# Output projection beside the last mixing iteration: three product banks in place of two

**Profiler page.** The page is one execution under the profiler, slowest core; times in us unless marked ns, Lnnn a source line. Parts: engine busy times, 40 slices in busy tenths (PEclk is TensorE's granted clock), DMA queues, the critical chain, the costliest instruction groups (busy, mean ns, idle before and its releaser), DMA issues.

```text
span 1164.1 us, 17414 instructions; the slowest of 8 cores (1155.2 to 1164.1 us)
## 1 busy us (share of the span) xinstructions
PE 995.9 (86%) x5121; PEld 487.8 (42%) x5220; DVE 698.1 (60%) x1235; ACT 347.6 (30%) x587; POOL 315.8 (27%) x267
## 2 busy tenths in 40 slices
PE   3968677777988986789999998899999998999857
PEld 1534333333534443334445444344454453444433
DVE  0278758778577777688964346453443444676665
ACT  1545444525456463331211111011111111322322
POOL 5425342302443222023244002212012000333334
PEclk9989889989999999899999999899999999999989
DMA  9715252519453452367666201515014000233333
GB/s 295 246 23 154 87 212 73 177 28 209 115 139 88 125 157 83 73 152 166 173 151 209 81 1 51 167 43 176 1 25 143 1 10 9 53 85 95 96 95 96
DMA packets 94588, 126.95 MB, mean 109 GB/s; under 512 B 57632, under 2 KB 63136, under 8 KB 94496
## 3 DMA queue, kind: packets, MB, share of 16 engines
q1 hardware_dynamic: 40608, 112.45, 30.9%
q10 hardware_dynamic: 53888, 13.38, 7.3%
HBM read 94.61 MB, written 17.83 MB: 97 GB/s over the span
## 4 chain that ended last, share of the span: by engine, by line
PE 54%; DVE 18%; issue 8%; ACT 6%; DMA 6%; POOL 4%; ACTq 2%; DVEq 1%; SPq 0%; POOLq 0%
PE psb L1526 12%; PE psb L1517 11%; PE psb L1540 11%; PE psb L552 8%; PE psb L1494 5%; DVE R L1751 2%; DVE st L1686 2%; DMA stage<-w_out 2%; DVE R L1702 2%; POOL rs L1804 2%; ACTq L1618 2%; PE psb L610 2%; ACT hb L1609 2%; DVE Z L982 1%; DMA stage<-wl 1%
## 5 line engine op out<-in xcount | busy, mean ns | idle before, releaser
L1540 PE MATMUL psb<-wds,actb 128*128 128x512 bf16 x729 | 180.2, 384 | 20.8 <-DVE R L1751 11.3
L1740 DVE TENSOR_TENSOR actb<-sgt,psb 128x512 bf16<-128x512 f32 (+2 forms) x110 | 66.7, 606 | 214.0 <-PE psb L1526 175.4
L1517 PE MATMUL psb<-hT,wgs 128*128 128x512 bf16 (+2 forms) x864 | 181.0, 350 | 6.2 <-ACT sgt L1633 5.2
L1526 PE MATMUL psb<-hT,wus 128*128 128x512 bf16 (+2 forms) x870 | 180.0, 349 | 3.2 <-DVE R L1675 2.6
L1633 ACT ACTIVATE sgt<-psb 128x512 f32<-128x512 f32 (+2 forms) x110 | 58.7, 533 | 369.6 <-PE psb L1517 340.0
L1751 DVE TENSOR_TENSOR R<-psb,R 128x512 f32<-128x512 f32 x204 | 136.9, 687 | 38.6 <-PE psb L1540 31.2
L1517 PEld LDWEIGHTS psb<-hT,wgs 128*128 128x128 bf16 x880 | 86.4, 99 | 90.0 <-issue 10.8
L1804 POOL TENSOR_TENSOR rs<-t2a,cm 128x1 f32<-128x1 f32 x34 | 44.2, 1300 | 285.7 <-DVE t2a L1691 285.7
L1526 PEld LDWEIGHTS psb<-hT,wus 128*128 128x128 bf16 x880 | 86.5, 98 | 80.0 <-issue 5.6
L552 PE MATMUL psb<-R,wA 128*128 128x512 bf16 x371 | 95.9, 407 | 25.8 <-POOL wA L231 19.6
L1540 PEld LDWEIGHTS psb<-wds,actb 128*128 128x128 bf16 x748 | 72.7, 99 | 107.6 <-issue 30.8
(11 more groups left out here) (177 smaller groups left out, 1317.5 us busy)
## 6 DMA issues: line engine op xcount, KB each, us to landing
stage<-wl SPq DMA_DIRECT2D x22, 512.0 KB, 5.2
stage<-wd SPq DMA_DIRECT2D x22, 512.0 KB, 5.3
stage<-wg SPq DMA_DIRECT2D x20, 512.0 KB, 5.1
stage<-wu SPq DMA_DIRECT2D x20, 512.0 KB, 5.4
xsl<-xp SPq DMA_DIRECT2D x16, 512.0 KB, 5.4
yp<-R SPq DMA_DIRECT2D x16, 512.0 KB, 2.9
stage<-xT SPq DMA_DIRECT2D x12, 512.0 KB, 6.6
R<-wl SPq DMA_DIRECT2D x10, 512.0 KB, 8.4
```

What stands on the lines that cost most here:

```text
L1517: r = e.matmul(ps[B_G][:, 0:n], lhsT=wgs[G % 2][:, k, hs(c)], rhs=hT[:, k, t0:t0 + n], start=(k == 0), stop=(k == 7))
L1526: r = e.matmul(ps[bank][:, 0:n], lhsT=wus[G % 2][:, k, hs(c)], rhs=hT[:, k, t0:t0 + n], start=(k == 0), stop=(k == 7))
L1540: r = e.matmul(ps[B_D[q]][:], lhsT=actb[(G * NB + b) % 2][:, c, hs(t - BTILES[b][0])], rhs=wds[G % 2][:, c, half(q)], start=(c == 0), stop ...
L1740: e.tensor_tensor(out=actb[(G * NB + b) % 2][:, c, 0:n], in0=sgt[m % 2][:, 0:n], in1=ps[u_bank(G, m)][:, 0:n], op=ALU.mult).then_inc(s["ac ...
```

**Starting point.**

| what | value |
| --- | --- |
| median of 3 runs | 1170.61 us (1168.83 to 1172.01) |
| profiled execution, its own time | 1165.68 us |
| span of its slowest core (4) | 1164.1 us |
| spans of its cores | 1155.2 to 1164.1 us |
| granted TensorE clock, mean by core | 0.958 to 0.968 |
| TensorE matmul busy | 995.9 us (86%) |
| VectorE busy | 698.1 us (60%) |
| ScalarE busy | 347.6 us (30%) |
| GpSimd busy | 315.8 us (27%) |

**Task.**

```python
def decoder_layer(x, p, pos, lb, s_a, s_b, w_in, ..., w_out, ln1_g, ln1_b, w_ffn_gate, w_ffn_up, w_ffn_down, ...):
    mix, s_a_new, s_b_new = token_mixer(x, pos, lb, s_a, s_b, w_in, a_norm_g, b_norm_g, b_norm_b, w_out)  # ends in concat(o_a, o_b) @ w_out
    h = layer_norm(DN_ALPHA * x + mix, ln1_g, ln1_b)
    ffn = (jax.nn.silu(h @ w_ffn_gate) * (h @ w_ffn_up)) @ w_ffn_down
    h = layer_norm(DN_ALPHA * h + ffn, ln2_g, ln2_b)
    gate = jax.nn.sigmoid(h @ w_ple_gate + b_ple_gate)
    y = h + gate * (p.astype(h.dtype) @ w_ple_proj)
    return y, s_a_new, s_b_new
```

**Change tried.** The 14 halves of the first seven tiles go round the banks 0, 1 and 2 instead of 1 and 2. A half waits until the half three before it is emptied, in place of two before it. Since bank 0 is also the bank of the gate product, the wait for all 14 halves moves from before the first up product to before the first gate product. For the tiles from 7 on the banks stay 5 and 6, with the waits they had between them.

```diff
+        def wout_bank(n):
+
+            return ps[n % 3] if n < 2 * K0 else ps[B_W[n % 2]]
+
         def wout(e, t):
-            banks = (1, 2) if t < K0 else B_W
...
             if t == K0:
                 e.wait_ge(s["mix"], MIXED)
             for q in range(2):
-                if t:
-                    e.wait_ge(s["r1"], 2 * t - 1 + q)
+                n = 2 * t + q
+                if t < K0 and n >= 3:
+                    e.wait_ge(s["r1"], n - 2)
+                if t > K0:
+                    e.wait_ge(s["r1"], n - 1)
                 for k in range(8):
-                    r = e.matmul(ps[banks[q]][:], lhsT=hT[:, k, hs(t)], ...)
+                    r = e.matmul(wout_bank(n)[:], lhsT=hT[:, k, hs(t)], ...)
                 r.then_inc(s["pe_wo"], 1)
...
 (gate_up)
                 if m:
                     e.wait_ge(s["sg"], m)
+                else:
+
+                    e.wait_ge(s["r1"], 2 * K0)
                 for k in range(8):
                     r = e.matmul(ps[B_G][:, 0:n], lhsT=wgs[G % 2][:, k, hs(c)], ...)
                 r.then_inc(s["pe_g"], 1)
                 if m >= 2:
                     e.wait_ge(s["act"], m if G == NG - 1 else m - 1)
-                elif m == 0:
-
-                    e.wait_ge(s["r1"], 2 * K0)
                 bank = u_bank(G, m)
...
 (residual)
-                e.scalar_tensor_tensor(out=R[:, t, half(q)], ..., in1=ps[((1, 2) if t < K0 else B_W)[q]][:],
+                e.scalar_tensor_tensor(out=R[:, t, half(q)], ..., in1=wout_bank(2 * t + q)[:],
                                        op0=ALU.mult, op1=ALU.add).then_inc(s["r1"], 1)
```

More of the change, by code:

```diff
@@ L1490, in wout @@
             for q in range(2):
-                if t:
-                    e.wait_ge(s["r1"], 2 * t - 1 + q)
+                n = 2 * t + q
[3 more added lines that the diff above has]
+                    e.wait_ge(s["r1"], n - 1)
                 for k in range(8):
-                    r = e.matmul(ps[banks[q]][:], lhsT=hT[:, k, hs(t)], rhs=w16[:, k, half(q)], start=(k == 0), stop=(k == 7))
+                    r = e.matmul(wout_bank(n)[:], lhsT=hT[:, k, hs(t)], rhs=w16[:, k, half(q)], start=(k == 0), stop=(k == 7))
                 r.then_inc(s["pe_wo"], 1)
@@ L1674, in residual @@
                     e.wait_ge(s["d_x%d" % (t % 2)], 16 * (t // 2 + 1))
-                e.scalar_tensor_tensor(out=R[:, t, half(q)], in0=xsl[t % 2][:, half(q)], scalar=float(ALPHA), in1=ps[((1, 2) if t < K0 else B_W)[q]][:],
+                e.scalar_tensor_tensor(out=R[:, t, half(q)], in0=xsl[t % 2][:, half(q)], scalar=float(ALPHA), in1=wout_bank(2 * t + q)[:],
                                        op0=ALU.mult, op1=ALU.add).then_inc(s["r1"], 1)
```

**Estimate beforehand.** The prediction took VectorE, not the number of banks, to bound iteration 8's hand-over to the feed-forward block. It summed 0 gained and about 1.8 us lost, nearly all kept to the end, to 1172.2 us, range 1168 to 1176.

**Effect.** Run time stayed within half a per cent, up by 0.25%.

The changed kernel takes 1172.03 us (median of 20 runs) against 1168.36 us of the kernel before run beside it; the ratio is 1.0025 with a 95% interval of 1.0013 to 1.0036, so about 2.9 us slower (1.5 to 4.2). The two medians lie further apart, 3.7 us, because they are taken over all 20 runs and the ratio over the fast ones alone (18 after, 17 before), without the five in the slow state, which took 4 to 8% longer. The profiled execution after took 1168.31 us; its slowest core is core 3 with a span of 1166.8 us.

What follows compares the result with a forecast made beforehand.

Steps and rivals of the forecast that it cites:

- the third bank gains nothing: Output projection, iteration 8: the 0.94 us wait before tile 6 goes, but VectorE's own list sets the end; 0 gained.
- the moved wait puts the gate product on the path: First gate product: starts at 509.23 instead of 504.70, PE idles about 5.4 us; adds 1.7 to 1.9 us.
- the delay is kept to the end: After the hand-over: PE leads the chain from 509 on, so nearly all of about 1.8 us lost is kept.
- The size: Hand-over to the feed-forward block: eight matmuls added at the fast rate, 1.7 to 1.9 us, about 1.8 us lost.
- the slow stretch: Matmuls after PE's idle: eight took 3.13 us against 1.89; lasts as long as before, on the gate instead of the up.
- The strongest way out that was named: Tile 6's halves 0.94 us earlier and a later PE gap swallow the slip; 1169.7 us, no separate chance given.

**Why the prediction was right.**

The main cause: with 14 halves going round three banks the 13th lands in bank 0, the gate product's own, so the first gate product has to wait until VectorE is nearly through with them. Its 8 matmuls used to run beside VectorE's last work; now they run behind it, and TensorE comes to them after a longer idle stretch and at half its clock. The stretch from the end of the last residual half to the start of the second unit's gate product (the hand-over) grew from 6.37 to 9.25 us in the mean of eight cores, and the kernel became 2.9 us slower (ratio 1.0025, interval 1.0013 to 1.0036).

- That the third bank gains nothing: right. The only wait it can remove is 0.94 us on TensorE before tile 6, and it did remove it. But VectorE sets when the last residual half ends, and counted from the projection's first matmul that came 61.7 us later both with the change and without it (on the slowest core of either profile). With the third bank but the gate product free to start early again, the up product waited 3.75 us in place of 2.64 and the kernel took 1.0005 of the time before (0.9993 to 1.0017): the saved time became wait.
- That the moved wait puts the gate product on the path: right. TensorE was forecast to idle 5.4 us and did for 5.47 us. With two banks and only the wait moved, the hand-over was 8.86 us, and from the last residual half to the end of the span the cores took 656.03 us in the mean, as with the whole change (656.07) and not as before it (653.97; one profile each). The time of that kernel, 1.0012 (0.999 to 1.0034), is too coarse to show the loss by itself. That it is the moved wait and not the bank rests on the hand-overs and on the three banks with the gate product free to start early, whose interval leaves out 1.0025.
- That the delay is kept to the end: right. With the first gate product made five times, 32 matmuls more, the hand-over grew by another 7.08 us and the time by 0.0060 of 1168 us, 7.0 us.
- The size: the forecast took 1.8 us, and the hand-over grew by 2.88 us. The term that was mis-sized is the slow stretch, the matmuls at the lower clock level behind the idle stretch, which I let last as long as before. The trace I read was of one core that had it before too. On three of the eight cores there was none before (5.32 us hand-over against 7.00 on the others): behind the wait of 2.64 us the clock fell on five cores only, behind 5.47 us on all eight. With the wait filled by idle matmuls the hand-over was 7.05 us on every core at a granted clock of 1.00, so the slow rate costs 2.20 us in the mean after the change; before, it cost 1.05 us in the mean (1.68 us on five cores, none on three). So 2.88 us is 1.73 us for the gate product at full rate (7.05 less 5.32) and 1.15 us more of slow rate. Of these 1.15 us, 0.63 come from the three more cores and 0.52 from a fall that costs 2.20 us in place of 1.68. The 1.8 us had only the gate product.
- The time: 1172.2 us was forecast and 1172.03 measured, and that they agree to 0.2 us is luck. The forecast added 1.6 us to the 1170.61 us of three runs; beside the changed kernel the one before took 1168.36 us. The base was 2.3 us too high and the loss too small, by 2.1 us against the medians and by 1.3 us against the ratio. The measured interval, 1.5 to 4.2 us, holds the forecast loss; that it was too small is seen in the hand-overs.
- The strongest way out that was named, an earlier tile 6 and a later gap that swallows the slip, did not happen: what came earlier became wait, and the slip was kept.

Not all of the moved wait comes from the bank. The code has the first gate product wait for all 14 halves, but bank 0 is free after the 13th. The last two took 1.28 us on VectorE, so waiting for 13 would let the gate product start about 0.6 us earlier, an estimate that no run tried.

On the rate: on the slowest core of the changed kernel the granted clock was 1.00 while the projection ran, averaged 0.73 over the idle stretch and was 0.50 through the gate product, then 1.00 again. The Trainium skill, "TensorE: Matmul & The Clock Gate", Part 1 (What's actually happening), says that the array has two levels, 1.2 and 2.4 GHz, and that recent activity decides which one it gets; the trace agrees, with 3.57 us for 8 matmuls at the lower and 1.89 us at the upper. The same part says that the number of slow matmuls varies from run to run of one kernel; the trace shows the like between the cores of one execution, with hand-overs of 8.97 to 9.71 us on cores running the same program.

On the bank: the Trainium skill, "Perfetto Trace Analysis", Optimizing Tensor Performance (Matmuls), says that independent groups of matmuls should rotate through different banks so that emptying one overlaps the next group's matmuls. Here two banks did that already but for 0.94 us, and the third one was not free: it belonged to the next stage's first product. What this bought was measured at nothing, and the price at 2.9 us.

What stays open: how much of the slow rate's 2.2 us reaches the end was not settled by the time, since the kernel with the wait filled by idle matmuls took 1.0016 (1.0001 to 1.0032). The order of work ahead of the hand-over hardly changes, but its length varies from core to core and run to run by more than the loss (iteration 8 alone between 58.4 and 63.4 us in both kernels), which is why the hand-over had to be read from the traces. From the last residual half to the end of the span the mean of the eight cores grew by 2.1 us, within the 1.5 to 4.2 us of the timed runs.

**What to carry to other kernels.**

Before a buffer is added to a rotation, look for the engine that sets the end of the stage: here a wait of the producer that ended while the consumer was busy with its own list was worth nothing. When the new buffer belongs to the next stage, ask which buffer the last round uses, because the next stage's first write waits for it; shifting the rotation by one, so that the borrowed bank is the first to be done with, took the hand-over from 9.25 back to 7.13 us, though not below the 6.37 us of two banks. And read a hand-over on all cores, not on the slowest alone: here three of eight had no slow stretch before the change, which the slowest core could not show.

**What the runs showed of the hardware that was not expected.**

These figures come from one profiled execution of each kernel. After the same 2.64 us without a matmul, with the same program, five cores ran most of their next 8 matmuls at the lower clock level and three ran all of theirs at the upper one (up product 2.97 to 3.13 us against 1.89 us). After 3.74 us (three banks, the gate product free to start early), 4.37 us (two banks, only the wait moved) and 5.47 us (the changed kernel) all eight cores fell to the lower one. The price of one such fall, against the same hand-over at the upper level, was 1.7 to 2.7 us.

The clock does not have to fall while TensorE idles. On core 4 before the change it was still 1.00 at the end of the 2.64 us, averaged 0.93 over the first 0.57 us of the up product and was 0.50 behind that: the fall came when the matmuls were running again. After 5.47 us the gate product took 3.57 us on all eight cores, the lower level from its first matmul on.
